# One form of job for every expert in a mixture-of-experts loop

## What was changed

Every job runs in the form with two groups of 64 columns. The branch on the kind of job, the form with four groups and everything that was kept for it (the second number in `nbc`, its matmuls, the 256 added to the first slot, the semaphore `sum_step`) are gone. Both halves of the previous job's combination now stand behind unit 3. On VectorE the up half is clipped ahead of the selection of tokens, and the product with the sigmoid comes after it.

```diff
@@ -696,13 +696,10 @@
 
             keep_clock(1, 3)
             pe.wait_ge(S["nb_ok"], 1)
-            nb, few_neg = nbc[:, 8:9], nbc[:, 10:11]
+            nb = nbc[:, 8:9]
             trie = cst[0:E, C_TRIE:C_TRIE + E + 1]
             mm(ps[0:JOBS, 3, 0:E], nb.to_broadcast([E, JOBS]), trie[:, 1:E + 1], start=True, stop=True)
-            mm(ps[0:JOBS, 3, E:2 * E], nb.to_broadcast([E, JOBS]), ident[0:E, 0:E], start=True, stop=True)
-
-            mm(ps[0:JOBS, 3, 2 * E:3 * E], nb.to_broadcast([E, JOBS]), trie[:, 1:E + 1], start=True, stop=False)
-            mm(ps[0:JOBS, 3, 2 * E:3 * E], few_neg.to_broadcast([E, JOBS]), ident[0:E, 0:E], start=False,
+            mm(ps[0:JOBS, 3, E:2 * E], nb.to_broadcast([E, JOBS]), ident[0:E, 0:E], start=True,
                stop=True).then_inc(S["end_ps"], 1)
             pe.wait_ge(S["G_ok"], 1)
             for t in range(TH):
@@ -720,87 +717,79 @@
                stop=True).then_inc(S["row_ps"], 1)
             keep_clock(2, 3)
 
-            def slots_column(job):
-
-                return pe.value_load(tab[0:1, bass.ds(T_B + job, 1)], min_val=0, max_val=2 * SEQ - SLOT)
-
             def bias_down(t):
 
                 for n in range(2):
                     mm(ps[:, 2 * t + n, :], GT[:, t * P:(t + 1) * P], bd[:, n * 512:(n + 1) * 512],
                        start=True, stop=True)
 
-            def combine(parts, step, done=None):
-
-
-
-                slots, width = P // parts, D // parts
-                for t in (range(TH) if parts == 4 else [step]):
-                    for half in range(2):
-                        n = half if parts == 2 else 2 * half + step
-                        col = 0 if parts == 2 else width * step
-                        on = slice(slots * n, slots * n + slots)
-                        last = mm(ps[:, 2 * t + half, col:col + width], selGT[on, t * P:(t + 1) * P],
-                                  y_sb[on, 0:width], start=False, stop=True, skip_group_check=True)
-                    if done is not None and (parts == 2 or step == 1):
-                        last.then_inc(done, 1)
-                return last
-
-            def combine_before(job, step, done=None):
-
-                if step == 0:
-                    pe.wait_ge(S["y_sb"], job)
-                    pe.wait_ge(S["selT_sb"], job)
-                with pe.If(slots_column(job - 1) >= SEQ):
-                    if step == 1:
-                        pe.wait_ge(S["sum_step"], job)
-                    last = combine(4, step, done)
-                    if step == 0:
-                        last.then_inc(S["sum_step"], 1)
-                with pe.Else():
-                    last = combine(2, step, done)
-                    if step == 0 and done is None:
-                        last.then_inc(S["sum_step"], 1)
-
-            def add_before(job, step):
+            def combine(step, done=None):
+
+                for half in range(2):
+                    on = slice(SLOT * half, SLOT * half + SLOT)
+                    last = mm(ps[:, 2 * step + half, :], selGT[on, step * P:(step + 1) * P], y_sb[on, :],
+                              start=False, stop=True, skip_group_check=True)
+                if done is not None:
+                    last.then_inc(done, 1)
+
+            def add_before(job):
+
                 with pe.If(job < 1):
                     pe.wait_ge(S["GT_sb"], 1)
                     pe.wait_ge(L["bd"], 16)
-                    bias_down(step)
+                    for t in range(TH):
+                        bias_down(t)
                 with pe.Else():
-                    combine_before(job, step)
+                    pe.wait_ge(S["y_sb"], job)
+                    pe.wait_ge(S["selT_sb"], job)
+                    for t in range(TH):
+                        combine(t)
 
             pe.wait_ge(S["tab_ok"], 1)
 
-            def work(turn, m, job, parts, ends=False):
-
-
-                slots, width = P // parts, F // parts
-                pe.wait_ge(S["xg_ok"], job + 1)
+            def gate_up(turn, m, ends):
+
                 for bank in range(2):
-                    for g in range(parts):
-                        mm(ps[slots * g:slots * g + slots, GATE + bank, 0:width], bsel[:, 0:slots],
-                           b3[:, bank * F + width * g:bank * F + width * g + width], start=True, stop=False)
+                    for g in range(2):
+                        mm(ps[SLOT * g:SLOT * g + SLOT, GATE + bank, :], bsel,
+                           b3[:, bank * F + 512 * g:bank * F + 512 * g + 512], start=True, stop=False)
                 for u in range(GU_UNITS):
                     last_unit = u == GU_UNITS - 1
                     if ends and u >= 2:
                         keep_clock(2, TR)
-                    if last_unit:
-                        add_before(job, 0)
                     pe.wait_ge(arrived[place(m, u)], arrival(turn, m, u))
                     seq = ([(bank, k) for bank in range(2) for k in range(2)] if last_unit else
                            [(bank, k) for k in range(2) for bank in range(2)])
                     for bank, k in seq:
                         kk = 2 * u + k
-                        for g in range(parts):
-                            last = mm(ps[slots * g:slots * g + slots, GATE + bank, 0:width],
-                                      xgT[:, kk * SLOT:kk * SLOT + slots],
-                                      weights(m, u)[:, k, bank * F + width * g:bank * F + width * g + width],
+                        for g in range(2):
+                            last = mm(ps[SLOT * g:SLOT * g + SLOT, GATE + bank, :], xgT[:, kk * SLOT:(kk + 1) * SLOT],
+                                      weights(m, u)[:, k, bank * F + 512 * g:bank * F + 512 * g + 512],
                                       start=False, stop=(kk == KC - 1))
                         if last_unit and (bank, k) == (0, 1):
                             last.then_inc(S["gate_ps"], 1)
                     last.then_inc(used[u], 1)
-                add_before(job, 1)
+
+            def down(turn, m, ends):
+
+                for d in range(2):
+                    if ends:
+                        keep_clock(1 + d, TR)
+                    pe.wait_ge(arrived[place(m, GU_UNITS + d)], arrival(turn, m, GU_UNITS + d))
+                    for k in range(4):
+                        g, j = divmod(4 * d + k, 4)
+                        for n in range(2):
+                            last = mm(ps[SLOT * n:SLOT * n + SLOT, Y, :],
+                                      actT[:, j * P + SLOT * g:j * P + SLOT * g + SLOT],
+                                      weights(m, GU_UNITS + d)[:, k, 512 * n:512 * n + 512],
+                                      start=(d == 0 and k == 0), stop=(d == 1 and k == 3))
+                    last.then_inc(used[GU_UNITS + d], 1)
+
+            def work(turn, m, job, ends=False):
+
+                pe.wait_ge(S["xg_ok"], job + 1)
+                gate_up(turn, m, ends)
+                add_before(job)
                 pe.wait_ge(S["selG_ok"], job + 1)
                 for t in range(TH):
                     last = nc.tensor.transpose(ps[:, Y, t * P:(t + 1) * P],
@@ -809,23 +798,11 @@
                 pe.wait_ge(S["sel_ok"], job + 2)
                 gather(range(KC // 2))
                 pe.wait_ge(S["act_ok"], job + 1)
-                transposes([(act_b[:, j * P:(j + 1) * P], P) for j in range(width // P)],
-                           ps[:, TR, :]).then_inc(S["actT_ps"], 1)
+                transposes([(act_b[:, j * P:(j + 1) * P], P) for j in range(4)], ps[:, TR, :]).then_inc(S["actT_ps"], 1)
                 gather(range(KC // 2, KC))
                 pe.wait_ge(S["actT_sb"], job + 1)
                 pe.wait_ge(S["selT_sb"], job + 1)
-                for d in range(2):
-                    if ends:
-                        keep_clock(1 + d, TR)
-                    pe.wait_ge(arrived[place(m, GU_UNITS + d)], arrival(turn, m, GU_UNITS + d))
-                    for k in range(4):
-                        g, j = divmod(4 * d + k, width // P)
-                        for n in range(parts):
-                            last = mm(ps[slots * n:slots * n + slots, Y, 0:width],
-                                      actT[:, j * P + slots * g:j * P + slots * g + slots],
-                                      weights(m, GU_UNITS + d)[:, k, width * n:width * n + width],
-                                      start=(d == 0 and k == 0), stop=(d == 1 and k == 3))
-                    last.then_inc(used[GU_UNITS + d], 1)
+                down(turn, m, ends)
 
             def expert(turn, m, ends=False):
 
@@ -833,11 +810,7 @@
                 blocks = pe.value_load(tab[0:1, bass.ds(T_NB + e, 1)], min_val=1, max_val=MAXBLK)
                 before = pe.value_load(tab[0:1, bass.ds(T_J + e, 1)], min_val=0, max_val=JOBS)
                 with pe.Fori(0, blocks) as blk:
-                    job = pe.snap(before + blk)
```

(38 more changed lines are left out.)

## The computation

```python
logits = (xt @ w_router + b_router).astype(jnp.float32)
top_val, top_idx = lax.top_k(logits, TOP_K)          # 4 of 32
gates = jax.nn.softmax(top_val, axis=-1)
...
gu = xb @ w_gu[eb] + b_gu[eb]                        # 1024 -> 2048
gate = jnp.minimum(gu[:, :D_EXPERT], SWIGLU_LIMIT)
up = jnp.clip(gu[:, D_EXPERT:], -SWIGLU_LIMIT, SWIGLU_LIMIT)
glu = gate * jax.nn.sigmoid(gate * SWIGLU_ALPHA)
return ((up + 1) * glu) @ w_down[eb] + b_down[eb]    # 1024 -> 1024
```

## The kernel as it stood

| | before |
|---|---|
| time, median of 3 runs | 1329.38 us (1325.09 to 1331.24) |
| span of the profiled execution | 1328.2 us |
| expert loop within it | 222.6 to 1311 us |
| PE busy | 973.6 us, 73% |
| weight loads of PE | 489.7 us, 37% |
| DVE busy | 257.1 us, 19% |
| ACT busy | 188.7 us, 14% |
| mean transfer rate | 337 GB/s over the span |
| mean granted TensorE clock | 0.865 |

### Its profile

How to read it: one execution, slowest core, us unless ns; L and a number is a source line. 1 busy time by engine, 2 the same in 40 slices (tenths; PEclk the granted TensorE clock), 3 DMA queues, 4 the chain that set the end, 5 groups by cost and what they waited for, 6 DMA issues and landing times.

```text
span 1328.2 us, 22729 instructions
## 1 busy us (share of the span) xinstructions
PE 973.6 (73%) x9464; PEld 489.7 (37%) x9465; DVE 257.1 (19%) x549; ACT 188.7 (14%) x338; POOL 42.6 (3%) x33
## 2 busy tenths in 40 slices
PE   4968998759588674755793894773958599558876
PEld 2745745424233342432232332441424245224333
DVE  1067433201111111211111111120202022002112
ACT  1104422101101111111011101110101011102011
POOL 0150021000000000000000000000000000000000
PEclk9889997879889787887797887886978799779888
DMA  9977647965999999999779899999999608994980
GB/s 355 320 307 288 254 157 300 416 279 224 402 372 393 408 416 416 415 415 414 318 284 416 334 377 416 416 415 391 414 414 415 280 0 329 415 397 189 418 346 34
DMA packets 84081, 450.57 MB, mean 339 GB/s; under 512 B 4340, under 2 KB 6460, under 8 KB 51068
## 3 DMA queue, kind: packets, MB, share of 16 engines
q1 hardware_dynamic: 82684, 445.77, 83.6%
q0 software_dynamic: 832, 2.39, 0.5%
q10 hardware_dynamic: 416, 0.00, 0.0%
HBM read 447.09 MB, written 1.06 MB: 337 GB/s over the span
## 4 chain that ended last, share of the span: by engine, by line
PE 64%; issue 23%; DVE 8%; ACT 2%; DMA 1%; SPq 1%; DVEq 0%
PE ps L796 29%; PE ps L824 14%; PE ps L743 4%; PE ps L503 2%; PE ps L604 2%; PE ps L446 2%; DVE mem L1287 2%; PE ps L782 2%; DMA mem<-in_w_ada_dram 1%; DVE mem L1285 1%; DVE mem L1278 1%; PE ps L655 1%; PE ps L521 1%; DVE mem L1281 1%; PE ps L495 1%
## 5 line engine op out<-in xcount | busy, mean ns | idle before, releaser
L796 PE MATMUL ps<-mem 128*32 128x256 f32 (+1 forms) x3840 | 417.4, 480 | 0.0
L796 PEld LDWEIGHTS ps<-mem 128*32 128x32 f32 (+1 forms) x3840 | 168.5, 131 | 233.8 <-issue 186.2
L782 PE MATMUL ps<-b,mem 96*32 96x256 bf16 (+1 forms) x240 | 26.1, 410 | 288.7 <-issue 288.7
L1278 DVE TENSOR_SCALAR mem<-ps 128x512 f32<-128x512 f32 x37 | 25.6, 692 | 887.1 <-PE ps L796 887.1
L824 PE MATMUL ps<-mem 128*32 128x256 f32 (+1 forms) x1920 | 183.6, 431 | 3.0
L782 PEld LDWEIGHTS ps<-b,mem 96*32 96x32 bf16 (+1 forms) x240 | 6.0, 109 | 311.3 <-issue 311.3
L994 ACT ACTIVATE mem<-mem 128x512 f32<-128x512 f32 x37 | 23.3, 630 | 680.8 <-DVE mem L1278 680.8
L824 PEld LDWEIGHTS ps<-mem 128*32 128x32 f32 (+1 forms) x1920 | 76.3, 116 | 92.3 <-issue 57.5
L743 PE MATMUL ps<-mem 32*128 32x256 f32 (+1 forms) x480 | 85.6, 465 | 1.4 <-issue 1.2
L681 PE MATMUL ps<-mem 128*128 128x64 bf16 x1824 | 66.6, 194 | 0.0
L681 PEld LDWEIGHTS ps<-mem 128*128 128x128 bf16 x1824 | 64.7, 99 | 1.0
(11 more groups left out here) (198 smaller groups left out, 581.2 us busy)
## 6 DMA issues: line engine op xcount, KB each, us to landing
mem<-in_w_gu_dram SPq DMA_DIRECT2D x128, 2048.0 KB, 17.6
mem<-in_w_down_dram SPq DMA_DIRECT2D x64, 2048.0 KB, 17.0
mem<-in_w_ada_dram SPq DMA_DIRECT2D x11, 2048.0 KB, 12.6
mem<-in_w_in_dram SPq DMA_DIRECT2D x3, 2048.0 KB, 19.1
mem<-in_w_o_dram SPq DMA_DIRECT2D x1, 4096.0 KB, 22.0
mem<-in_w_ada_dram SPq DMA_DIRECT2D x2, 1024.0 KB, 18.5
mem<-rows POOLq DMA_DIRECT2D x4, 512.0 KB, 5.4
mem<-in_w_in_dram SPq DMA_DIRECT2D x1, 1664.0 KB, 19.6
```

Of the source, the lines that this page charges most:

```text
L782: mm(ps[slots * g:slots * g + slots, GATE + bank, 0:width], bsel[:, 0:slots], b3[:, bank * F + width * g:bank * F + width * g + width], st ...
L796: last = mm(ps[slots * g:slots * g + slots, GATE + bank, 0:width], xgT[:, kk * SLOT:kk * SLOT + slots], weights(m, u)[:, k, bank * F + wid ...
L1278: v.tensor_scalar(gm, ps[:, 4, :], LIMIT, None, ALU.min).then_inc(S["gm_ok"], 1)
```

## On the chip

Run time went down by 6.8%.

The changed kernel takes 1238.93 us (median of 4 runs, 1237.03 to 1243.07), the kernel before 1330.31 us beside it. The ratio is 0.9318, with a 95% interval of 0.9291 to 0.9344: 6.8% faster. 1250 us was forecast, in a range of 1236 to 1290. The profiled execution took 1237.03 us, its span is 1235.0 us.

The account below looks back on a forecast made before the run. Instruction-fetch waits, 288.7 us, were taken to hold the loop. From a 1328.2 us span, -77.9 for the loop, -1.2 for the end and -0.5 for routing gave 1248.6, a time of 1250 us, range 1236 to 1290.

Parts of the forecast that it names:

- What bounds the kernel: Expert loop: PE's 288.7 us of waiting ahead of a job's first matmul is for instructions, not weights.
- (c): Ahead of each job's first matmul: the waits are for weights after all, so the kernel gets slower, 1349 us; chance 7%.
- (d): Jobs on PE: speed lost under nearly unbroken work, or jobs longer than counted; 2.2 us a job brings 1330; chance 9%.
- The turn is resident: Jump back after three experts: the loop's 4.7 to 5 pieces of code stay loaded, so no wait at all.
- (a): Jump back at each turn: 4.56 us plus about 1.4 of slow start, nine times, 1260 us; chance 14%.
- (b): Jump back at each turn: only two code blocks count, 9.0 + 1.4 us each, 1300 us; chance 10%.
- A fetch of 6 us: Instruction queue: one piece of code takes about 6 us behind weights, which hides under a 26 us job.
- VectorE's order costs nothing: After unit 3: VectorE's 2.8 us ends under PE's 3.2 us, cost zero; without that cover 0.3 us a job, 11 us.
- The L job of 25.95 us: Each job of two groups of 64 on PE: stays at 25.95 us, 9.9 us longer than one of four groups.
- The sum: Whole span: stretches led by PE and by weights, plus end and routing gains, give 1248.6 us against 1328.2 profiled.
- the routing: Routing: two small matmuls and three small VectorE operations fewer, -0.5 us, bounds 0 and -1.
- What is late next: Expert loop after the change: PE itself for 20 experts and the weights for about 12.

Follow-up runs that it names:

- run 4: Kernel before, with both bodies in the code but every job taking the wide one and jumping over the narrow one: 1478.86 us, ratio 1.1141.
- run 9: Changed kernel plus 80 never-run matmuls an expert behind a condition read on the chip: 1341.76 us in a single run.
- run 8: Kernel before, with weight loads from the tenth on bringing only half of each unit, same jobs: 1244.76 us.
- run 12: Changed kernel plus 45 never-run matmuls an expert behind a condition read on the chip: 1239.19 us in a single run.
- run 11: Changed kernel without fillers, plus a second, narrow gate/up part for the first and second expert of each turn: 1237.08 us, ratio 0.9311.
- run 3: Changed kernel with one half of the combination put back ahead of unit 3, VectorE's new order kept: 1249.52 us, ratio 0.9411.
- run 10: Changed kernel without fillers, plus a second, narrow gate/up part for the second expert of each turn: 1214.81 us, ratio 0.9146.
- run 5: Changed kernel with 27 dead matmuls an expert that were dropped at build, so in effect the changed kernel again: span 1236.4 us.
- run 1: Changed kernel again, unaltered, as the yardstick: 1237.88 us, ratio 0.9339.
- run 6: Changed kernel with 54 dead matmuls an expert that were dropped at build, so in effect the changed kernel again: span 1235.1 us.
- run 7: Changed kernel with 80 dead matmuls an expert that were dropped at build, so in effect the changed kernel again: span 1236.3 us.
- run 2: Changed kernel without the filler matmuls in and behind the last expert's job: 1230.74 us, ratio 0.9275.

## Looking back

### Why the prediction was right

**What bounds the kernel: right.** That the 288.7 us were waits for code was read from which pairs of bodies had which wait, and from the packets. Run 4 shows it with the same jobs, run 9 with one form alone. Rival (c), weights, is out by runs 4 and 8. So is (d), a slower PE: jobs stand 25.50 us apart in long rows, at a granted clock of 0.986 over the whole run.

**The turn is resident: right.** Rivals (a) and (b) are out: 0.6 us of waiting in 37 jobs. Rival (b), a window of two pieces, stood at 1300 us. The Trainium skill (Runtime: NRT & Kernel Launch, "Instruction fetch mechanics") says that a taken branch out of the current two-block window stalls for a fetch; neither the changed kernel nor run 12 shows that on PE. The same section gives PE 128 KiB, refilled in blocks of 16 KiB, which makes eight; that agrees with runs 11 and 12: 7.2 to 7.4 pieces stay, 8.3 do not.

**A fetch of 6 us "while the weights fill the queues": right.** Pieces come 5.8 to 6.6 us apart in a turn's wait of the kernel before, and 2.7 to 3.5 us apart where the queues are empty (run 8). The expectation of run 8 went further, to less than half of the waits, and that failed.

**VectorE's order costs nothing: right, but its reserve was mis-sized.** The cover holds in the changed kernel; without it a job is 0.59 us longer, not 0.3 (run 3).

**The L job of 25.95 us: mis-sized by 0.45 us.** It is 25.50 us. Of this 0.36 us comes with the joining of the two halves ("the matmul time is the same"), which I had taken as zero; the rest is that I counted from matmul starts to a job of another form. Run 10 shows that part: 25.60 us from a wide job to a narrow one (746.69 to 772.29), 25.50 to a wide one.

**The sum: 1248.6 us of span forecast, 1235.0 measured.** The 13.6 us, in order: expert 25's unit 3 comes at 971.35, not at 977.5 (978.0 less the 0.5 of the routing), 6.2 us early. Of these, 3.7 are the start of the loop, at 218.4 and not at 222.1; the rest is shorter jobs at the beginning and transfers at 418 instead of 415 GB/s. The eight jobs and the last one behind it take 3.4 us less (a job's 0.45 us again). What follows the loop is 11.9 us and not 15.9: the kernel before waited 2.18 us for code there too, which I had left in; ScalarE starts on the final combination 1.2 us after its first matmul (1224.05 to 1225.22), where it was 3.4, a gain of 2.2 and not 1.2; 0.8 us are left. 6.2 + 3.4 + 4.0 = 13.6. All of these misses go the same way, so none hid another. The lower end of the range, 1236, was given as 0.3 us a job saved; in 37 jobs that is 11 us and 1239, about what was measured.

**The early start of the loop is partly chance.** From 212 to 216 us the clock granted was 0.50 in the profile of before and 1.00 in that of after. These are the windows of before, of after, and of run 5, which runs the same work as after:

```profile
212.00:216.00 4.00, 4.00 (x21) 2.31 (x21) 2.21 (x13) 0.00 (x0) 0.00 (x0) 0.50 1.02 412
```

```profile
212.00:216.00 4.00, 3.53 (x65) 2.38 (x64) 2.62 (x18) 0.57 (x1) 0.00 (x0) 1.00 1.01 418
```

```profile
212.00:216.00 4.00, 4.00 (x32) 2.31 (x32) 2.54 (x16) 0.00 (x0) 0.00 (x0) 0.53 1.01 426
```

Run 5 starts its loop at 219.93, after at 218.39 us: 1.5 us, most likely the clock's. The other profiles of the same work divide in the same way: 1.00 and a start at 218.58 and 218.74 us (runs 1 and 6), 0.56 and 219.79 us (run 7). The 2.7 us between before and run 5, at nearly the same clock, are more than the 0.5 us of the routing; 0.9 of them is idle time of PE right ahead of the first job (1.43 against 0.56 us), the rest was not taken apart.

**What is late next** came nearly as forecast: PE in three stretches, weights in the two between them, from expert 9 (forecast 10) to 13 and from 19 (forecast 20) to 25. Within the loop the transfers stop only at experts with several jobs.

### What to carry to other kernels

Count the code of a loop as you count its data. Here a TensorE loop of up to some 7.2 pieces of 16.4 KB ran without a fetch, one of 8.3 paid 4 to 8 us at one or two places in most turns, and one of 9.4 did so where the surplus was only jumped over; a second, faster body for a special case must earn more than that, and one for a third of the experts did (run 10) where one for all did not. A wait whose length depends on which code was left and entered, and not on data, is the sign. And look again, after a change, at whatever was put there to hold the clock up: the fillers of the last expert took 7 us of the path and gave nothing back (run 2).

### What the runs showed of the hardware that was not expected

- A piece of code of 16.4 KB comes 5.8 to 6.6 us behind the one before it in a turn's wait with the weights at 412 GB/s, and still 2.7 to 3.5 us behind it with empty queues; half the weight traffic takes a quarter off all code waits, 216 against 288.7 us (run 8).
- A wait for code costs more than itself: with the slow start behind it, some 2.4 us a job (run 4), as the granted clock is 0.50 for the first matmuls, 1.06 against 0.43 us for the same four.
- Code that is never run costs fetches like code that is: 109 packets with 80 dead matmuls an expert, 17 with 45 (runs 9 and 12).
- Going back and forth between combination and gate/up comes with up to 0.36 us a job for the same matmuls (before against after; run 3 has the same 14.97 us for gate/up and one half).
